# A hybrid decoder layer on eight cores: order of loads at the start, of keys and values, of the conv taps and of the last mix tile

## The edit

SyncE issues five of the eight constants ahead of x, then chunks 0 and 1 of x at once; chunk 1 has four buffers of its own, xq, which lie where the values' weights wv come later. GpSimd issues wk1 and the rest when the last tile of chunk 0 has landed, and wv0 and wv1 when parts of chunk 1 are scaled. TensorE, ScalarE and VectorE go through keys 0, keys 1, values 0, values 1 and then chunk by chunk. The norm of chunk 1 is taken while keys 0 are made (its squares after the first two key tiles, its sums after the second and third), that of chunk 2 in values 0. A chunk's first key tile waits for its four channel groups one by one. GpSimd expands the taps, between its ring loads. TensorE starts the first four output tiles with mix tiles 0 to 14 and adds the sixteenth when it is there.

```diff
--- before.py
+++ after.py
+    WV0 = pos[0]
+    xq = [sb(f"xq{i}", [128, 4, 512], F32) for i in range(4)]
+    pos[0] = WV0
...
     def pool_program(e):
         for i in range(8):
+            if i == 1:
+                e.wait_ge(*T.at("xp3", 0))
             e.dma_start(out=wk[i][:], in_=wk_d[i]).then_inc(*T.dma(f"wk{i}", 0))
         for i in range(2):
+            e.wait_ge(*T.at("hT", (1, 2 * i + 1)))
             e.dma_start(out=wv[i][:], in_=wv_d[i]).then_inc(*T.dma(f"wv{i}", 0))
...
         e.wait_ge(*T.at("hT", (7, 3)))
-        for n in range(RI["gate", 4]):
+        for n in range(4):
+            load_ring(n)
+        e.wait_ge(*T.at("const4", 0))
+        for c in range(8):
+            if c >= 2:
+                load_ring(2 * c + 2)
+                load_ring(2 * c + 3)
+            elif c == 1:
+                load_ring(4)
+                load_ring(5)
+            taps(e, c)
+        for n in range(18, RI["gate", 4]):
...
+    def taps(e, c):
+
+        e.wait_ge(*T.at("tapc", c))
+        if c >= 2:
+            e.wait_ge(*T.at("conv", 4 * (c - 2) + 3))
+        t3 = tapc[:].rearrange("p (k r) -> p k r", r=16).unsqueeze(2).to_broadcast([128, 48, 8, 16])
+        h3 = half[:].unsqueeze(1).unsqueeze(3).to_broadcast([128, 48, 8, 16])
+        e.tensor_tensor(out=wcv[c % 2][:], in0=t3, in1=h3, op=ALU.mult).then_inc(*T.up("wcv", c))
...
+    def x_of(k):
+        return (xq, "xq") if k == 1 else (xp, "xp")
+
     def sp_x(e, k):
+        buf, name = x_of(k)
         for pc in range(4):
-            if k:
-                e.wait_ge(*T.at("hT", (k - 1, pc)))
-            e.dma_start(out=xp[pc][:], in_=xT[k, pc]).then_inc(*T.dma(f"xp{pc}", k))
+            if k >= 2:
+                e.wait_ge(*T.at("hT", (0 if k == 2 else k - 1, pc)))
+            e.dma_start(out=buf[pc][:], in_=xT[k, pc]).then_inc(*T.dma(f"{name}{pc}", k))
...
+            if m == 1 and 1 <= k < 6:
+                sp_x(e, k + 2)
...
+        sp_k(e, 0)
+        sp_x(e, 2)
+        sp_k(e, 1)
+        sp_v(e, 0)
+        sp_v(e, 1)
+        for k in range(2, 8):
+            sp_k(e, k)
+            sp_v(e, k)
...
+    def pe_k(e, k, after):
+        for hp in range(8):
+            if k == 0:
+                e.wait_ge(*T.at(f"wk{hp}", 0))
+            if 8 * k + hp >= 4:
+                e.wait_ge(*T.at("kTo", (k, hp - 4) if hp >= 4 else (k - 1, hp + 4)))
+            for c in range(16):
+                if hp == 0 and c % 4 == 0:
+                    e.wait_ge(*T.at("hT", (k, c // 4)))
+                m = e.matmul(bank(KB[hp % 4]), lhsT=wk[hp][:, c, :], rhs=hT[:, c, (k % 4) * 512:(k % 4) * 512 + 512],
+                             start=(c == 0), stop=(c == 15))
+            m.then_inc(*T.up("kproj", (k, hp)))
+            after(hp)
...
+                elif k == 1:
+                    pe_knorm(e, 0, 7)
+                if k == 0 and 1 <= hp < 3:
+                    pe_ss(e, 1, 2 * hp - 2)
+                    pe_ss(e, 1, 2 * hp - 1)
+                if 2 <= hp < 6 and 2 <= k < 7:
                     pe_ss(e, k + 1, hp - 2)
...
+                if n == 0 and k != 1:
+                    pe_knorm(e, 1 if k == 0 else k, 7)
+                if k == 0 and n % 2:
+                    pe_ss(e, 2, n // 2)
+            return do
+
+        pe_k(e, 0, after_k(0))
+        pe_k(e, 1, after_k(1))
+        pe_v(e, 0, after_v(0))
+        pe_v(e, 1, after_v(1))
+        for k in range(2, 8):
+            pe_k(e, k, after_k(k))
+            pe_v(e, k, after_v(k))
...
+            if k == 0 and hp < 2:
+                act_xnorm(e, 1, 2 * hp)
+                act_xnorm(e, 1, 2 * hp + 1)
+            if k == 0 and hp == 2:
+                act_rs(e, 1)
+            if 2 <= k < 7 and hp < 4:
+                act_xnorm(e, k + 1, hp)
+            if 2 <= k < 7 and hp == 6:
+                act_rs(e, k + 1)
...
+            if k == 0:
+                act_xnorm(e, 2, m)
+        if k == 0:
+            act_rs(e, 2)
...
+                if k == 0 and 2 <= hp < 6:
+                    dve_hT(e, 1, hp - 2)
...
-                if k + 1 < 8 and m < 2:
+                if 1 <= k < 7 and m < 2:
                     dve_hT(e, k + 1, 2 * m)
                     dve_hT(e, k + 1, 2 * m + 1)
...
-        taps(0)
...
-            if c == 0:
-                taps(1)
-            elif c >= 2:
-                taps(c)
...
-            if n == 0:
-                for c in range(15):
-                    e.wait_ge(*T.at(f"mixl{c}", 0))
-                e.wait_ge(*T.at("mixb", (7, 3)))
             if n >= 8:
                 e.wait_ge(*T.at("ot", n - 8))
-            for c in range(16):
-                m = e.matmul(bank(n % 8), lhsT=mix[:, c, 128 * tt:128 * tt + 128], rhs=wo[cb][:, c, :], start=(c == 0), stop=(c == 15))
+            if n < 4:
+                if n == 0:
+                    e.wait_ge(*T.at("exp", 191))
+                    e.wait_ge(*T.at("mixl", 14))
+                    e.wait_ge(*T.at("wo0", 0))
+                    for k in range(4):
+                        for c in range(15):
+                            e.matmul(bank(k), lhsT=mix[:, c, 128 * k:128 * k + 128], rhs=wo[0][:, c, :], start=(c == 0), stop=False)
+                    e.wait_ge(*T.at("mixb", (7, 3)))
+                m = e.matmul(bank(n), lhsT=mix[:, 15, 128 * n:128 * n + 128], rhs=wo[0][:, 15, :], start=False, stop=True)
+            else:
+                for c in range(16):
+                    m = e.matmul(bank(n % 8), lhsT=mix[:, c, 128 * tt:128 * tt + 128], rhs=wo[cb][:, c, :],
+                                 start=(c == 0), stop=(c == 15))
...
     def sp_program(e):
+        for k, (dst, src) in enumerate(CONSTS[:5]):
+            e.dma_start(out=dst, in_=src).then_inc(*T.dma(f"const{k}", 0))
         sp_x(e, 0)
-        for k, (dst, src) in enumerate(CONSTS):
+        sp_x(e, 1)
+        for k, (dst, src) in enumerate(CONSTS[5:], 5):
```

More of the change, by code:

```diff
@@ L268, in build_once, with sp_k, sp_v @@
     KB = (0, 1, 2, 4)
+    def x_of(k):
+        return (xq, "xq") if k == 1 else (xp, "xp")
     def sp_x(e, k):
+        buf, name = x_of(k)
         for pc in range(4):
-            if k:
-                e.wait_ge(*T.at("hT", (k - 1, pc)))
-            e.dma_start(out=xp[pc][:], in_=xT[k, pc]).then_inc(*T.dma(f"xp{pc}", k))
-    def sp_kv(e):
[L277 to L291, removed]
+            if k >= 2:
+                e.wait_ge(*T.at("hT", (0 if k == 2 else k - 1, pc)))
+            e.dma_start(out=buf[pc][:], in_=xT[k, pc]).then_inc(*T.dma(f"{name}{pc}", k))
+    def sp_k(e, k):
+        g0 = (k % 4) * 1024 + (k // 4) * 512
+        for hf in range(2):
+            e.wait_ge(*T.at("kTo", (k, 4 * hf + 3)))
+            e.dma_start(out=kT_s[4 * hf:4 * hf + 4, :, g0:g0 + 512].rearrange("h p n -> p h n"),
+                        in_=kTo[hf][:]).then_inc(*T.dma(f"kst{hf}", k))
+    def sp_v(e, k):
+        for m in range(4):
+            e.wait_ge(*T.at("vlo", (k, m)))
+            e.wait_ge(*T.at("vhi", (k, m)))
+            r0 = (k // 4) * 512 + m * 128
+            e.dma_start(out=v_s[:, k % 4, r0:r0 + 128, :].rearrange("h j e -> j h e"),
+                        in_=vst[m % 2][:]).then_inc(*T.dma(f"vst{m % 2}", (k, m)))
+            if m == 1 and 1 <= k < 6:
+                sp_x(e, k + 2)
+    def sp_kv(e):
+        sp_k(e, 0)
[6 more added lines that the diff above has]
+            sp_v(e, k)
     def act_xnorm(e, k, pc):
@@ L295, in act_xnorm @@
             e.wait_ge(*T.at("ss", (k, pc - 2) if pc >= 2 else (k - 1, pc + 2)))
-        e.wait_ge(*T.at(f"xp{pc}", k))
-        e.activation(out=sqx[pc % 2][:], in_=xp[pc][:], func=AF.Square).then_inc(*T.up("sqx", (k, pc)))
+        buf, name = x_of(k)
+        e.wait_ge(*T.at(f"{name}{pc}", k))
+        e.activation(out=sqx[pc % 2][:], in_=buf[pc][:], func=AF.Square).then_inc(*T.up("sqx", (k, pc)))
     def act_rs(e, k):
@@ L322, in dve_hT @@
             c = 4 * pc + c4
-            m = e.scalar_tensor_tensor(out=hT[:, c, g * 512:g * 512 + 512], in0=xp[pc][:, c4, :], scalar=gcol[:, c:c + 1],
+            m = e.scalar_tensor_tensor(out=hT[:, c, g * 512:g * 512 + 512], in0=x_of(k)[0][pc][:, c4, :], scalar=gcol[:, c:c + 1],
                                        in1=rsb[k % 2][:], op0=ALU.mult, op1=ALU.mult)
@@ L329, in dve_hT, with pe_knorm, pe_v @@
                           ).then_inc(*T.up("tail", k))
+    def pe_k(e, k, after):
[11 more added lines that the diff above has]
+            after(hp)
+    def pe_knorm(e, k, hp):
+        e.wait_ge(*T.at("ksq", (k, hp)))
+        if 8 * k + hp:
+            e.wait_ge(*T.at("kln", (k, hp - 1) if hp else (k - 1, 7)))
+        e.matmul(bank(3), lhsT=onesbd, rhs=ksq[hp % 2][:], start=True, stop=True).then_inc(*T.up("knorm", (k, hp)))
+    def pe_v(e, k, after):
+        for n in range(8):
+            mt, cb = n // 2, n % 2
+            t0 = (k % 4) * 512 + mt * 128
+            if k == 0 and n < 2:
+                e.wait_ge(*T.at(f"wv{n}", 0))
+            if 8 * k + n >= 2:
```

(91 more changed lines are left out.)

## What the kernel has to compute

```python
def hybrid_layer(x, norm_g, w_in, conv_w, conv_b, conv_norm_g, conv_norm_b,
                 conv_pw_w, conv_pw_b, q_norm_g, k_norm_g, w_out):
    h = rms_norm(x, norm_g)
    z = h @ w_in
    a_val, a_glu, a_gate, q, k, v, b_gate = jnp.split(z, SPLIT_POINTS, axis=-1)
    u = a_val * jax.nn.sigmoid(a_glu)
    u = causal_depthwise_conv(u, conv_w, conv_b)          # width 31
    u = jax.nn.silu(layer_norm(u, conv_norm_g, conv_norm_b))
    u = u @ conv_pw_w + conv_pw_b
    y_a = u * jax.nn.silu(a_gate)
    q = rms_norm(q.reshape(bsz, s, N_HEADS, HEAD_DIM), q_norm_g)
    k = rms_norm(k.reshape(bsz, s, N_HEADS, HEAD_DIM), k_norm_g)
    v = v.reshape(bsz, s, N_HEADS, HEAD_DIM)
    o = dilated_attention_mixture(q, k, v).astype(x.dtype)  # three (window, dilation) patterns
    y_b = o.reshape(bsz, s, ATTN_WIDTH) * jax.nn.silu(b_gate)
    y = jnp.concatenate([y_a, y_b], axis=-1) @ w_out
    return x + y
```

## Where the time went without the edit

| what | number |
|---|---|
| time, median of 3 (lowest to highest) | 1742.73 us (1742.45 to 1743.72) |
| the profiled execution: time, span of its slowest core | 1739.41 us, 1737.9 us |
| spans of the eight cores | 1729.0 to 1737.9 us |
| TensorE busy, VectorE, ScalarE, GpSimd (share of the span) | 90%, 41%, 37%, 6% |
| DMA throughput in the first two fortieths of the span | 202 and 200 GB/s |
| first 60 us: bytes of the casting queue and of SyncE's queue | 7.19 MB and 4.31 MB |
| the first and the second x tile: ScalarE starts on them | 9.52 and 15.10 us |
| x issue to landing, median | 13.3 us |
| one expansion of taps on VectorE, 128 x 6144 (L629) | 6.6 us, eight in all |
| one multiply on GpSimd, 128 x 512 float32 (L983) | 1.14 to 1.44 us |
| TensorE's last matmul of attention ends | 1499.07 us |

### Its profile

One profiled execution on the slowest core, in us unless ns is written; L12 is line 12 of the kernel. 1 busy time (PEld: TensorE's weight loads), 2 busy tenths in 40 slices (PEclk: granted clock), 3 DMA queues, 4 the chain that ended last, 5 costly groups with the idle time before them and its releaser, 6 DMA issues.

```text
span 1737.9 us, 25432 instructions; the slowest of 8 cores (1729.0 to 1737.9 us)
## 1 busy us (share of the span) xinstructions
PE 1567.5 (90%) x9376; PEld 779.3 (45%) x9376; DVE 711.3 (41%) x903; ACT 643.9 (37%) x959; POOL 97.6 (6%) x123
## 2 busy tenths in 40 slices
PE   0599999999999799998999998988888887689999
PEld 0244444444444355555444443444444444334444
DVE  0332234133223336556270001468888887412121
ACT  1325433532531011222366312068888887400000
POOL 1000000000000000000000000002211222100000
PEclk9899999999999899999999999999999996899999
DMA  9842442344142235334266921165544446895443
GB/s 202 200 114 77 137 146 64 106 146 129 63 88 58 59 62 99 73 63 99 52 134 156 183 48 23 73 164 129 133 121 129 125 128 158 229 230 194 152 151 133
DMA packets 166343, 209.98 MB, mean 121 GB/s; under 512 B 111824, under 2 KB 128720, under 8 KB 160208
## 3 DMA queue, kind: packets, MB, share of 16 engines
q1 hardware_dynamic: 158304, 168.50, 32.9%
q0 software_dynamic: 7920, 39.85, 14.4%
HBM read 189.91 MB, written 58.26 MB: 143 GB/s over the span
## 4 chain that ended last, share of the span: by engine, by line
PE 77%; DVE 7%; DMA 7%; issue 5%; ACT 4%; SPq 0%; ACTq 0%; DVEq 0%; POOL 0%; POOLq 0%
PE PP L365 13%; PE PP L498 13%; PE PP L464 12%; PE PP L352 12%; PE PP L1035 11%; PE PP L800 4%; PE PP L548 3%; PE PP L905 3%; DMA flag<-flag 3%; DMA xr<-xres 2%; DVE pt L993 2%; PE PP L870 2%; ACT pt L951 1%; PE PP L312 1%; DVE tot L1006 1%
## 5 line engine op out<-in xcount | busy, mean ns | idle before, releaser
L352 PE MATMUL PP<-hT,wk 128*128 128x512 bf16 x1024 | 231.7, 381 | 17.3 <-DVE hT L323 17.3
L464 PE MATMUL PP<-hT,ring 128*128 128x416 bf16 x1280 | 232.1, 342 | 12.5 <-DVE u L657 12.5
L1035 PE MATMUL PP<-wo,mix 128*128 128x512 bf16 x1024 | 225.1, 383 | 10.3 <-DVE mix L1019 5.8
L951 ACT ACTIVATE pt<-PP 128x1024 bf16<-128x1024 f32 x192 | 190.3, 1019 | 96.4 <-PE PP L870 96.0
L365 PE MATMUL PP<-wv,hT 128*128 128x512 bf16 x1024 | 223.6, 379 | 0.0
L498 PE MATMUL PP<-hT,ring 128*128 128x512 bf16 x1024 | 221.5, 379 | 0.0
L464 PEld LDWEIGHTS PP<-hT,ring 128*128 128x128 bf16 x1280 | 125.7, 98 | 115.7 <-issue 16.2
L993 DVE TENSOR_TENSOR pt<-pt,masks 128x1024 bf16<-128x1024 bf16 x192 | 148.1, 797 | 44.0 <-ACT pt L951 42.7
L352 PEld LDWEIGHTS PP<-hT,wk 128*128 128x128 bf16 x1024 | 100.4, 98 | 139.5 <-issue 19.8
L1035 PEld LDWEIGHTS PP<-wo,mix 128*128 128x128 bf16 x1024 | 101.0, 99 | 134.2 <-issue 16.0
L498 PEld LDWEIGHTS PP<-hT,ring 128*128 128x128 bf16 x1024 | 100.2, 98 | 121.1 <-issue 0.5
(11 more groups left out here) (77 smaller groups left out, 1317.2 us busy)
## 6 DMA issues: line engine op xcount, KB each, us to landing
xp<-xT SPq DMA_DIRECT2D x32, 1024.0 KB, 13.3
ring<-wsm POOLq DMA_DIRECT2D x40, 512.0 KB, 7.5
xr<-xres SPq DMA_DIRECT2D x64, 256.0 KB, 2.7
out<-ot SPq DMA_DIRECT2D x64, 256.0 KB, 2.1
v_s<-vst SPq DMA_DIRECT2D x32, 384.0 KB, 4.7
vcl<-v_s SPq DMA_DIRECT2D x32, 384.0 KB, 5.1
kT_s<-kTo SPq DMA_DIRECT2D x16, 512.0 KB, 3.0
kT<-kT_s SPq DMA_DIRECT2D x8, 1024.0 KB, 10.2
```

What stands on the lines that cost most here:

```text
L352: m = e.matmul(bank(KB[hp % 4]), lhsT=wk[hp][:, c, :], rhs=rhs(c), start=(c == 0), stop=(c == 15))
L464: m = e.matmul(bank(b + n % 2)[:, 0:CH], lhsT=w[:, ck, :], rhs=hT[:, ck, CH * k:CH * k + CH], start=(ck == 0), stop=(ck == 15))
L951: e.activation(out=pt[n % 3][:], in_=PP[n % 2][:], func=AF.Exp, scale=0.125).then_inc(*T.up("exp", n))
L1035: m = e.matmul(bank(n % 8), lhsT=mix[:, c, 128 * tt:128 * tt + 128], rhs=wo[cb][:, c, :], start=(c == 0), stop=(c == 15))
```

## Timing with the edit

Run time went down by 2.9%.

The changed kernel took 1692.16 us (median), the kernel before 1742.97 us in the same comparison: a ratio of 0.9705, 95% interval 0.9686 to 0.9724, so 48 to 55 us less. The profiled execution took 1690.73 us, its slowest core 1689.2 us; before it was 1739.41 and 1737.9 us. Both slowest cores are core 3, so their traces stand side by side.

The account below looks back on a forecast made before the run. TensorE was taken to bound the kernel (90% busy), the change being worth what it takes from TensorE's idle stretches. Start 18, conv stage 20, end 0: 1742.7 - 18 - 20 = 1704.7 us; predicted 1704 us, range 1690 to 1720.

Parts of the forecast that it names:

- The start: Up to the end of keys 0: with constants first, keys 0 end near 82 us instead of 100, 18 us less (12 to 30).
- The step that failed: In keys 0, after the third key tile: TensorE waits for the sums of chunk 1, to about 65 us.
- The conv stage: VectorE no longer expands taps, so TensorE's waits of 12.5 and 7.0 us behind expansions go; counted 20 us.
- The clock's share: Conv stage, after the 7.0 us wait behind the eighth expansion: a lower granted clock gave about 1 us more.
- The size on GpSimd: Conv stage: an expansion on GpSimd takes 14 to 17 us, twelve times its 128 x 512 multiply, with 32 us per channel tile.
- The rival: Conv stage: GpSimd needs some 45 us per expansion, six channel tiles wait about 13 us each; 1783 us; slower 0.05.
- The end: Output stage: TensorE starts 5.8 us earlier but stands 10 us, not 4.5, for the fifth residual tile; counted 0.

## Afterwards

### Why the prediction was right, and where its steps missed

**The main cause.** The forecast was 1704 us, range 1690 to 1720, faster; measured 1692.16 us. The time comes from two places, and each was shown alone: the new start, 28.2 us (0.9838, 0.9816 to 0.9859), and the expansion of conv taps on GpSimd, 22.1 us (0.9873, 0.9855 to 0.9891). With the third part, the last mix tile last (1.0004, 0.9993 to 1.0016), they sum to 49.6 us; the whole is 51.4 us (1742.97 x 0.0295). Direction and places were right, but the forecast counted 18 and 20 us where the traces have 26.9 and 23.8. Both terms were too small, and the measured time lies only 2 us inside the range.

**Why the start was late before.** In the kernel before, the small constants that gate everything were issued behind x and beside the casting loads of wk and wv. TensorE waited 41.5 us for the ones, and hT for the flag until 53.3 us. From 25 to 40 us its DMA queues show this (packets, MB written, share of the time of 16 engines; q0 is the casting queue, q1 that of SyncE):

```profile
DMA packets 1294, 2.65 MB, mean 177 GB/s; under 512 B 696, under 2 KB 696, under 8 KB 1271
## 3 DMA queue, kind: packets, MB, share of 16 engines
q0 software_dynamic: 649, 2.36, 89.8%
q1 hardware_dynamic: 645, 0.30, 10.0%
```

The two queues moved the same number of packets. SyncE's were mostly tiny ones, so the casting queue had nine tenths of the engines' time, and 0.30 MB of SyncE's data took the 15 us.

**The start: right in direction, mis-sized.** The step that failed is this: after the third key tile TensorE would wait until about 65 us for the sums of chunk 1, because 7.9 MB of x and wk would take another 40 us at the 202 GB/s of before. No such wait exists. Chunk 1 was in by about 45 us (issue to landing at most 35.3 us, the last issued by 10.0 us), and keys 0 ended at 72.5 us, not 82. I counted 18 us; the traces have 26.9 us. Two things in it were wrong. The rate: 202 GB/s belonged to a mix with the casting queue. And the bytes: chunk 1 did not have to wait for all of wk, and part of it came before 25 us. By then 5.78 MB had landed, of which chunk 0 and wk0 are 4.7, and from 25 to 45 us SyncE's queue moved another 3.43 MB beside 1.60 MB of wk. (Five key tiles of 3.6 us from 65 us end at 83 us, not 82, a slip that changes little.) That chunk 0 came when it was said to (24.65 us, against about 24) was luck: the first 10 us moved 89 GB/s, and the next 15 us 326. The stretch from 10 to 25 us, after and then before:

```profile
DMA packets 688, 4.89 MB, mean 326 GB/s; under 512 B 91, under 2 KB 91, under 8 KB 91
## 3 DMA queue, kind: packets, MB, share of 16 engines
q1 hardware_dynamic: 688, 4.89, 100.0%
```
```profile
DMA packets 667, 3.70 MB, mean 247 GB/s; under 512 B 64, under 2 KB 64, under 8 KB 367
## 3 DMA queue, kind: packets, MB, share of 16 engines
q0 software_dynamic: 335, 1.24, 51.4%
q1 hardware_dynamic: 332, 2.46, 49.6%
```

With the engines to itself SyncE's queue, nearly all of it x, moves 326 GB/s. Before, the casting queue took half of the engines' time for a third of the bytes: 1.24 MB in 51.4% of 15 us is 161 GB/s at full share, against 331 GB/s for x (2.46 MB in 49.6%). The MB are bytes written; a weight is read as float32 and written as bfloat16, twice as many read as written, which fits the factor of two. Again the queues sent equal numbers of packets, 335 and 332, and in the kernel with early constants and all weights at once 453 and 458. The Trainium skill (DMA: Bandwidth & Descriptors, section "Queues, rings and completion order") says that each DMA engine takes packets in turn from the queues that have work. By that rule two busy queues send about equal numbers of packets, and the traces agree.

So it matters what stands beside the data needed next. With constants ahead of x but wk and wv all issued at once, the last tile of chunk 0 came at 42.2 us and the kernel took 1.0014 of before; with that and one wait that holds the weights until chunk 0 has landed, it took 0.9903; with keys of both chunks ahead of values, so that wv may come later, x buffers for both, and the wait for hT by groups, 0.9838. In the changed kernel with its constants moved behind both chunks of x again, TensorE waited 53.9 us for the ones, and the kernel took 1723.2 us, 31 us more. Early constants are not enough, and without them the gain of the start is gone. The prediction named the constants and the loads together, which holds; my later theory, that constants alone bring 15 to 20 us, was wrong.

**The conv stage: right, 20 us counted, 23.8 us in the traces.** The prediction said that TensorE's two waits behind an expansion of taps on VectorE would go, and they went (12.5 and 7.0 us to 0.6). The clock's share was mis-sized: I counted 1 us behind the second wait alone, and it is about 5 behind both (23.8 less the 18.9 us of waits). From 603 to 622 us, right behind the wait of 11.1 us, the granted clock was 0.87, a mean of the two levels of 1.2 and 2.4 GHz; from 822 to 827 us, behind the wait of 7.0 us, it was 0.55; before the first of these waits it was 1.00. The prediction also said nothing of why the second expansion was late: VectorE had stood 14.5 us for the DMA of its taps, which on GpSimd holds up no step of u. The size on GpSimd was off the other way: I said 14 to 17 us for an expansion, it took 10.6.

**The rival did not come.** The way to a slower kernel was an expansion of 45 us on GpSimd; it took 10.6. Nor did VectorE suffer beside it: its u steps took 1.379 us on average, against 1.383 before. The Trainium skill (SBUF — State Buffer, section "Who interferes with whom") says that a VectorE instruction with at most one input in SBUF, outside its two-port modes, does not contend with GpSimd. The u step reads th in SBUF and its other input in PSUM, so by that rule it does not contend, and the trace agrees.

**The end: 0 counted, and 0 it is.** The prediction said that TensorE would start the output stage earlier and lose it again at the next wait, for the fifth residual tile. The reason holds: with the last mix tile last, and nothing else changed, the kernel took 1.0004 of before, the wait at its start down from 5.8 to 1.6 us and that for the residual tile up from 4.5 to 8.5. Two sizes in it were off. In the changed kernel TensorE did not start 5.8 us but 1.6 us before the last mix tile allowed it (4.2 of the 5.8 us were spent on the reading back of mix tile 14, landed at 1452.6 us), and it stood 6.6 us later, not 10. The residual tile's time is not set by when it is issued: alone, the new order issued it 6.2 us later and it landed 0.4 us later. That the casting loads of wo cause this follows from the traces: they are issued from 1454.9 us, from then on the residual tiles come some 13 us apart, and from 1480 to 1494 us the casting queue had 94.7% of the engines' time. Moving these loads was not tried.

### What to carry to other kernels

Price a transfer by what shares the DMA engines with it: take the rate from a stretch with the same queues at work, and weigh a casting queue by the bytes it reads. A queue of tiny transfers beside a queue of big ones waits for a big packet at each of its own (645 packets and 0.30 MB in 15 us here). At a start, issue in the order of need and hold back by a wait what is needed later; the tiny loads that gate everything go first, but they bring nothing unless the big ones behind them are ordered too. A wait removed from an engine is worth nothing if the engine's next wait ends at a fixed time, so follow the chain to the second wait before counting. And look whether an engine that comes late was working or itself waiting: here VectorE stood 14.5 us for a DMA ahead of the 6.6 us of work.

### What the runs showed of the hardware that was not expected

- Five small constants ahead of x are not free: the first x tile came at 15.0 us instead of 8.2. In the first 10 us after the change 0.89 MB moved in 1132 packets, 973 of them under 512 bytes; with the constants behind x 1.81 MB moved in 261 packets (on core 0 of that kernel), and chunk 0 was in at 22.0 instead of 25.1 us.
- The same expansion, 128 x 6144 with both inputs broadcast, takes 6.63 us on VectorE and 10.63 us on GpSimd, a ratio of 1.60, though a plain 128 x 512 multiply took GpSimd 1.14 to 1.44 us, which would make 14 to 17.
